# Compression of keys and values: hidden units along the partitions, from stacked token pairs

## The diff under test

The evictions write `kvc` with channels along the partitions and tokens in order, as for the other column groups. At the start of the next stage 16 transfers from SBUF to SBUF make `pairs_`: for each of keys and values and each group, the 64 channels on partitions 0 to 63, and the same moved by one token on partitions 64 to 127. GpSimd clears a fifth group there and puts the position vector into it. TensorE now holds 128 columns of the weight matrix stationary and moves 155 columns (five groups of 31, at a stride of 16 tokens), for each of keys and values, two halves of the hidden units and 16 token pairs. The result has hidden units along the partitions; ScalarE applies Silu to it straight from PSUM. The copies that moved the array by a block, the read-out and the transposes are gone.

```diff
--- before.py
+++ after.py
@@ -2464,7 +2464,7 @@
         gates = sb("gates", [P, TT, 48], n1)
         n2 = ExitStack()
         qT = mixT
-        kvc = sb("kvc", [P, 2, 8, P], n2)
+        kvc = sb("kvc", [P, 4, T], n2)
         gl_done, t_out, gl_w, od_root, od_inv, od_tok, od_tok_set, gates_raw = (
             sem(n) for n in ("gl_done", "t_out", "gl_w", "od_root", "od_inv", "od_tok", "od_tok_set", "gates_raw"))
         inv_h = sb("inv_od", [P, T], n2)
@@ -2479,7 +2479,7 @@
                                                      gain=lambda k: V("mix1", k, 1), flip=flip)
         gl_weights = ring[:, gl % RING, 0:8 * 48].rearrange("p (k n) -> p k n", k=KD)
         with nc.Block() as block:
-            dests = [(qT[:, n, :], 0.125) for n in range(8)] + [(None, 1.0) for n in range(4)]
+            dests = [(qT[:, n, :], 0.125) for n in range(8)] + [(kvc[:, n, :], 1.0) for n in range(4)]
             dests += [(kr[:, n, :], -1.0) for n in range(4)] + [(vtok[:, n, :], 1.0) for n in range(4)]
 
             @block.tensor
@@ -2539,17 +2539,7 @@
                         n = q - 4
                         dst, scale = dests[n]
                         group_done(dve, n // 4)
-                        if 8 <= n < 12:
-                            for half in range(2):
-                                rows = slice(64 * half, 64 * half + 64)
-                                each = bank((n + 4 * flip) % 8)[rows].rearrange("p (n l r) -> p r l n", l=8, r=2)
-                                by = inv_h[rows, :].rearrange("p (n l r) -> p r l n", l=8, r=2)
-                                at = 32 * (2 * (n % 2) + half)
-                                for r in range(2):
-                                    ins = dve.tensor_tensor(kvc[64 * r:64 * r + 64, (n - 8) // 2, :, at:at + 32],
-                                                            each[:, r], by[:, r], ALU.mult)
-                            ins.then_inc(t_out, 1)
-                        elif n < 16:
+                        if n < 16:
                             dve.scalar_tensor_tensor(out=dst, in0=bank((n + 4 * flip) % 8), scalar=scale, in1=inv_h[:, :],
                                                      op0=ALU.mult, op1=ALU.mult).then_inc(t_out, 1)
                         else:
@@ -2570,12 +2560,10 @@
         kcb = sb("kcb", [P, 62], n3)
         vcb = sb("vcb", [P, NG * ND], n3)
         n6 = ExitStack()
-        next_ = sb("next_block", [P, 2, 8, P], n6)
-        raw = sb("hidden_raw", [P, 2, 256], n6)
-        r_done, r_cos, r_sin, r_out, shifted, pos_set = (
-            sem(n) for n in ("r_done", "r_cos", "r_sin", "r_out", "shifted", "pos_set"))
-        h_done, raw_out, h_turn, b_out, hid_out, w2_done = (
-            sem(n) for n in ("h_done", "raw_out", "h_turn", "b_out", "hid_out", "w2_done"))
+        pairs_ = sb("pairs", [P, 2, NG + 1, T], n6)
+        r_done, r_cos, r_sin, r_out, stacked = (sem(n) for n in ("r_done", "r_cos", "r_sin", "r_out", "stacked"))
+        h_done, b_out, hid_out, w2_done = sem("h_done"), sem("b_out"), sem("hid_out"), sem("w2_done")
+        pos_set, pos_clear = sem("pos_set"), sem("pos_clear")
         rope_order = (8, 9, 10, 11, 0, 1, 2, 3, 4, 5, 6, 7)
 
         def unroped(n):
@@ -2587,7 +2575,13 @@
         with nc.Block() as block:
             @block.sync
             def _(sync):
+                for kv in range(2):
+                    for g in range(NG):
+                        src = kvc[64 * (g % 2):64 * (g % 2) + 64, 2 * kv + g // 2, :]
+                        sync.dma_start(pairs_[0:64, kv, g, :], src).then_inc(stacked, 16)
+                        sync.dma_start(pairs_[64:P, kv, g, 0:T - 1], src[:, 1:T]).then_inc(stacked, 16)
                 feed(sync)
+                sync.wait_ge(stacked, 16 * 16)
 
             @block.tensor
             def _(pe):
@@ -2599,26 +2593,23 @@
 
                 for e in range(4):
                     turn(e)
-                def turn_hidden(kv):
-                    pe.wait_ge(raw_out, kv + 1)
-                    for m in range(2):
-                        last = pe.transpose(bank(6 + kv)[:, m * P:(m + 1) * P], raw[:, kv, m * P:(m + 1) * P], ident)
-                    last.then_inc(h_turn, 1)
-
+                pe.wait_ge(pos_set, 2)
                 for kv in range(2):
                     w = take(pe, f"{'kv'[kv]}w1").rearrange("p (l n) -> p l n", l=16)
-                    pe.wait_ge(pos_set, kv + 1)
-                    for l in range(16):
-                        blocks_ = (kvc if l < 8 else next_)[:, kv, l % 8, :]
-                        last = pe.matmul(bank(4 + kv)[:, 0:256], blocks_, w[:, l, :], start=(l == 0), stop=(l == 15))
-                        if l == 15:
-                            last.then_inc(h_done, 1)
-                        if l % 4 == 3:
-                            turn(4 + 4 * kv + l // 4)
-                        if kv == 1 and l == 3:
-                            turn_hidden(0)
-                    used(h_done, kv + 1)
-                turn_hidden(1)
+                    pe.wait_ge(stacked, 16 * 16)
+                    for m in range(2):
+                        b = 4 + 2 * kv + m
+                        for l in range(16):
+                            last = pe.matmul(psum[:, b * 512:b * 512 + 155].rearrange("p (a b) -> p a b", a=NG + 1),
+                                             w[:, l, m * P:(m + 1) * P],
+                                             pairs_[:, kv, :, 2 * l:2 * l + 30 * CMP_STRIDE + 1:CMP_STRIDE],
+                                             start=(l == 0), stop=(l == 15))
+                            if l % 8 == 7:
+                                e = 4 + 4 * kv + 2 * m + l // 8
+                                if l == 15:
+                                    last.then_inc(h_done, 1)
+                                turn(e)
+                    used(h_done, 2 * kv + 2)
                 pe.wait_ge(hid_out, 4)
                 w2 = take(pe, "cw2")[:, 0:256].rearrange("p (v m n) -> p v m n", v=2, m=2)
                 for par in range(2):
@@ -2635,6 +2626,10 @@
 
             @block.gpsimd
             def _(pool):
+                pool.memset(pairs_[:, :, NG, :], 0.0).then_inc(pos_clear, 1)
+                pool.wait_ge(pos_clear, 1)
+                for kv in range(2):
+                    pool.tensor_copy(pairs_[:, kv, NG, 0:32:2], V("pos")).then_inc(pos_set, 1)
                 for e, n in enumerate(rope_order):
                     if n >= 8:
                         pool.wait_ge(r_done, e + 1)
@@ -2651,24 +2646,14 @@
 
             @block.scalar
             def _(act):
-                for kv in range(2):
-                    here = kvc[:, kv, :, :].rearrange("p l n -> p (l n)")
-                    there = next_[:, kv, :, :].rearrange("p l n -> p (l n)")
-                    act.copy(there[:, 8 * P - 1:8 * P], here[:, 0:1])
-                    act.copy(there[:, 0:8 * P - 1], here[:, 1:8 * P]).then_inc(shifted, 1)
-                    act.wait_ge(shifted, kv + 1)
-                    act.copy(kvc[:, kv, :, 31], V("pos", 0, 8))
-                    act.copy(next_[:, kv, :, 31], V("pos", 8, 8)).then_inc(pos_set, 1)
-                for kv in range(2):
-                    act.wait_ge(h_done, kv + 1)
-                    act.copy(raw[:, kv, :], bank(4 + kv)[:, 0:256]).then_inc(raw_out, 1)
-                    act.wait_ge(h_turn, kv + 1)
-                    hidden = bank(6 + kv)[:, 0:256].rearrange("p (m g n) -> p m g n", m=2, g=NG)
-                    act.copy(posb[:, kv, :], hidden[:, :, 0, 31]).then_inc(b_out, 1)
-                    act.wait_ge(b_out, kv + 1)
-                    for m in range(2):
-                        act.activation(hidc[:, kv, m, :, :], hidden[:, m, :, 0:31], ACT.Silu,
-                                       bias=posb[:, kv, m:m + 1], scale=1.0).then_inc(hid_out, 1)
+                for n in range(4):
+                    kv, m = n // 2, n % 2
+                    b = (4 + n) * 512
+                    act.wait_ge(h_done, n + 1)
+                    act.copy(posb[:, kv, m:m + 1], psum[:, b + 124:b + 125]).then_inc(b_out, 1)
+                    act.wait_ge(b_out, n + 1)
+                    act.activation(hidc[:, kv, m, :, :].rearrange("p g n -> p (g n)"), psum[:, b:b + 124],
+                                   ACT.Silu, bias=posb[:, kv, m:m + 1], scale=1.0).then_inc(hid_out, 1)
                 act.wait_ge(w2_done, 1)
                 act.copy(kcb[:, :], psum[:, 4 * 512:4 * 512 + 62])
                 for j in range(4):
```

## The computation

```python
def compress_blocks(x, pos, w1, w2):
    b_sz, t_len, g_sz, d = x.shape
    r = CMP_BLOCK // CMP_STRIDE
    n_cmp = t_len // CMP_STRIDE - r + 1
    ch = x.reshape(b_sz, t_len // CMP_STRIDE, CMP_STRIDE, g_sz, d)
    blk = jnp.concatenate([ch[:, i:i + n_cmp] for i in range(r)], axis=2)
    blk = blk + pos[None, None, :, None, :].astype(x.dtype)
    blk = jnp.moveaxis(blk, 3, 2).reshape(b_sz, n_cmp, g_sz, CMP_BLOCK * d)
    return jax.nn.silu(blk @ w1) @ w2

def nsa_mixer(h, w_in, cmp_pos, cmp_k_w1, cmp_k_w2, cmp_v_w1, cmp_v_w2, w_out):
    ...
    kc_blk = compress_blocks(k_c, cmp_pos, cmp_k_w1, cmp_k_w2).astype(f32)
    vc_blk = compress_blocks(v_c, cmp_pos, cmp_v_w1, cmp_v_w2).astype(f32)
    ...
```

## Where the time went without the edit

| | us |
|---|---|
| time, median of 3 (2533.4 to 2536.36) | 2534.14 |
| time of the profiled execution | 2534.14 |
| span of its profile | 2532.2 |
| TensorE busy | 2344.0 (93%) |
| VectorE busy | 1009.8 (40%) |
| ScalarE busy | 743.1 (29%) |
| GpSimd busy | 160.0 (6%) |

### One profiled run, no edit

How to read it: one execution, slowest core, us unless ns; L and a number is a source line. 1 busy time by engine, 2 the same in 40 slices (tenths; PEclk the granted TensorE clock), 3 DMA queues, 4 the chain that set the end, 5 groups by cost and what they waited for, 6 DMA issues and landing times. The chain is left out here.

```text
span 2532.2 us, 34923 instructions
## 1 busy us (share of the span) xinstructions
PE 2344.0 (93%) x15038; PEld 1784.5 (70%) x15038; DVE 1009.8 (40%) x1696; ACT 743.1 (29%) x1257; POOL 160.0 (6%) x192
## 2 busy tenths in 40 slices
PE   6999999889999999985789999999997998999997
PEld 3545655768888778885767888887874556788885
DVE  2023366343333337554133433423446653442433
ACT  2124211232222224313223322422114552431331
POOL 0003100000000000012000000000023440000000
PEclk8999999799999999986579999998987998999999
DMA  7150013122232113100022222212200004122210
GB/s 300 54 204 34 1 68 133 39 78 90 79 116 100 51 67 128 39 34 3 3 77 90 100 88 87 92 70 100 100 3 1 1 2 166 67 100 100 100 67 33
DMA packets 15849, 194.12 MB, mean 77 GB/s; under 512 B 1744, under 2 KB 2384, under 8 KB 3792
## 3 DMA queue, kind: packets, MB, share of 16 engines
q1 hardware_dynamic: 14544, 187.57, 19.6%
q10 hardware_dynamic: 1152, 4.32, 0.4%
HBM read 189.78 MB, written 2.10 MB: 76 GB/s over the span
## 5 line engine op out<-in xcount | busy, mean ns | idle before, releaser
L1701 DVE TENSOR_TENSOR wsp_mlp<-ring,wsp_mlp 128x1024 fp32r<-128x1024 f32 x128 | 156.9, 1226 | 438.3 <-ACT wsp_mlp L1663 438.3
L1663 ACT CAST wsp_mlp<-ring 128x1024 fp32r<-128x1024 f32 x128 | 134.3, 1049 | 349.5 <-PE psum L1648 345.1
L1645 PE MATMUL psum<-hs_mlp,wsp_mlp 128*128 128x512 f32 x512 | 201.7, 394 | 8.1 <-DVE hs_mlp L1534 8.1
L1645 PE MATMUL psum<-acts_mlp,wsp_mlp 128*128 128x512 f32 x512 | 202.4, 395 | 0.0
L1647 PE MATMUL psum<-hs_mlp,wsp_mlp 128*128 128x512 f32 x512 | 201.3, 393 | 0.0
L1648 PE MATMUL psum<-hs_mlp,wsp_mlp 128*128 128x512 f32 x512 | 201.1, 393 | 0.0
L1648 PE MATMUL psum<-acts_mlp,wsp_mlp 128*128 128x512 f32 x512 | 199.4, 389 | 0.0
L1647 PE MATMUL psum<-acts_mlp,wsp_mlp 128*128 128x512 f32 x512 | 199.3, 389 | 0.0
L1701 DVE TENSOR_TENSOR wsp_ffn<-ring,wsp_ffn 128x1024 fp32r<-128x1024 f32 x66 | 80.9, 1226 | 236.6 <-ACT wsp_ffn L1663 236.6
L427 PE MATMUL psum<-hsev,wspev 128*128 128x512 f32 x672 | 158.1, 398 | 3.9 <-DVE wspev L407 3.9
L427 PEld LDWEIGHTS psum<-hsev,wspev 128*128 128x128 f32 x672 | 129.5, 193 | 32.1 <-DVE wspev L407 4.7
(11 more groups left out here) (435 smaller groups left out, 3963.1 us busy)
## 6 DMA issues: line engine op xcount, KB each, us to landing
ring<-weights SPq DMA_DIRECT2D x85, 2048.0 KB, 8.0
ring<-weights SPq DMA_DIRECT2D x3, 1024.0 KB, 4.8
xT<-xin SPq DMA_DIRECT2D x2, 1024.0 KB, 6.8
cst<-consts ACTq DMA_DIRECT2D x1, 1921.0 KB, 13.7
ring<-weights SPq DMA_DIRECT2D x1, 1280.0 KB, 5.6
mixT<-ctxin ACTq DMA_DIRECT2D x1, 1024.0 KB, 15.4
ring<-weights SPq DMA_DIRECT2D x2, 512.0 KB, 3.5
out<-xT SPq DMA_DIRECT2D x4, 256.0 KB, 2.1
```

The lines of the kernel that those rows point to most:

```text
L1645: pe.matmul(tile_bank(g, j), w_hi, src[:, 0, k0 + i, :], start=(first and i == 0), stop=False)
L1663: act.copy(wsp[:, q % 2, 0, :], raw_view(q)).then_inc(s["w_hi"], 1)
L1701: dve.tensor_tensor(wsp[:, q % 2, 1, :], raw_view(q), wsp[:, q % 2, 0, :].bitcast(F32), ALU.subtract).then_inc(s["w_lo"], 1)
```

## Expected

TensorE was taken to set the pace in the short stage between the odd layer's input projection and its compressed scores. Wait 4.3, clock 1.7 and columns 3.0, less tail 1.0, gave 8.0 us more: 2542 us, between 2537 and 2548.

## Timing with the edit

Change in run time: +0.9%.

With the change the kernel takes 2556.19 us (median, 2554.14 to 2559.82) against 2533.77 us (2532.7 to 2536.36) before: a ratio of 1.009, with a 95% interval of 1.0075 to 1.0104, or 19.0 to 26.4 us. It is slower by 22.4 us; 8 were forecast. The span of the profile grew from 2532.2 to 2554.8 us, by 22.6.

A forecast was written before the change was run, and what follows sets the result against it.

The forecast's parts named there:

- Direction: Whole kernel: slower expected, at a chance of 0.84, against 0.12 for unchanged and 0.04 for faster.
- what was removed, apart from the tail: In the stage before the compressed scores: ScalarE's shift copies and the strided evictions lie off TensorE's path; no saving counted.
- The passes: In the hidden products: 28032 columns instead of 24832 at 0.815 ns each, 2.6 us more, 3 with shorter passes' overhead.
- The wait for the transfers: Before the hidden products: 2 MB in 16 transfers at about 378 GB/s land near 1867.7; TensorE idles about 4.3 us.
- The slow clock behind the wait: After TensorE's new pause: a granted clock of 0.57 for 4 us comes again, a loss of about 1.7 us.
- The shorter tail: After the hidden products: 1.94 us of read-out, transposes and copies becomes about 0.9 us, so 1 us is saved.

## Afterwards

### Why the kernel became slower, and why the forecast was too small

The main cause is the step at which TensorE reads its moving operand. In the products of the hidden units the change moves 155 columns that lie 16 elements (64 bytes) apart in each group, and a pass (each fp32 product runs as two) then takes 0.262 us at full clock. With the same products reading neighbouring columns a pass took 0.134 us, and the whole kernel was 7.3 us slower than the kernel before (2542.03 against 2534.69 us in the same series) instead of 22.4. In the trace, the stage from its first rotation to the second weight matrix shrank from 53.16 to 38.37 us: 14.8 of the 25.8 us by which the change had lengthened it (before it lasted 27.39). The Trainium skill, page SBUF — State Buffer, section Door 1: The DMA port swizzle, says that SBUF is read in lines of 16 bytes and that a line needs two reads for full bandwidth. The trace agrees with that rule: in one kernel that read at four steps, steps of 1 and 2 fp32 elements took 0.135 and 0.142 us a pass, steps of 4 and 8 0.276 and 0.279. The same passage counts a step of four fp32 as free, and there the measurement differs.

Point by point:

- **Direction: right.** A slower kernel was forecast, and what was removed, apart from the tail, did lie off the path. Ahead of VectorE's strided evictions the two kernels are 1.30 us apart in the trace and behind them 1.29, so those bounded nothing; ScalarE's shift copies and position columns were done at 1860.99, ahead of the first hidden product at 1863.38.
- **The passes: this step failed, and it is the main miss.** The prediction priced a column at 0.815 ns, taken from a stage whose moving operand was contiguous, and got 2.6 to 3 us more for 128 passes of 155 columns. Measured, a column took 1.69 ns, and the stretch of the hidden products, from the first of them to ScalarE's first read behind the last, grew from 20.24 to 40.44 us, by 20.2. The number of hidden passes and their columns was right: at a step of one, 128 passes of 0.134 us would be 17.2 us at full clock, against 13.8 for the 64 passes before. The slice's step of `CMP_STRIDE` (16 elements) in the moving operand stands in the diff, but entered no term. A smaller slip made 0.815 ns too low: the 20.24 us were divided by the columns of eight rotations, but hold only 0.2 us of the last one, which starts at 1883.42. Eight passes of 256 columns alone took 1.72 us, 0.84 ns a column; that moves the term by about 0.1 us.
- **The wait for the transfers: mechanism right, size too small.** TensorE was expected to idle 4.3 us, from the final store's 378 GB/s. That store is issued by two queues, reads all 128 partitions and goes to memory outside the core. The 16 transfers within SBUF read and write 64 partitions each, moved about 200 GB/s, were issued 0.64 us apart on one queue, and let TensorE idle 6.60 us. With the transfers left out, the stage in the trace shortened by 7.3 us, to 45.90 (1863.73 to 1909.63). The kernel was then 13.7 us slower than the kernel before instead of 22.4, but the interval of 10.4 to 22.1 us is too wide for the time to show this by itself.
- **The slow clock behind the wait: it came, but cost almost nothing here.** A loss of 1.7 us was forecast. The granted clock was 0.50 for the first 16 passes, yet they took 4.36 us against 4.20 at full clock: at the step of 16 elements the rate hardly followed the clock. Without the wait the stretch of the hidden products took 39.94 us (1868.94 to 1908.88) instead of 40.44, so the slow clock cost about 0.5 us. At a step of one, the first run at half clock took 4.27 us and a later one 2.15: there the forecast loss appears, 2.1 us.
- **The shorter tail: right.** 1 us was forecast, and from ScalarE's first read to the second weight matrix it fell from 1.94 to 0.76 us.

The two losses, 14.8 us for the step and 7.3 for the transfers, were each measured by taking one of them away. They leave 3.7 of the 25.8 us: 3.4 for more columns at a step of one (17.2 against 13.8) and about 2 for the slow clock that shows once the step is gone, less 1.2 from the tail and about 0.2 for the transposes. So the sum closes to about half a microsecond, from one trace of each kernel; no kernel went without both at once. The change's exchange of roles shows no loss: with weights stationary, tokens moving, Silu straight from PSUM and the old contiguous arrays kept, the kernel took 2534.19 us against 2534.69 before in the same series (-5.6 to +4.6 us).

Two things stay open. Issues 0.64 us apart carry 128 KB each, which is those 200 GB/s, so the one queue could set the rate. But the 16 DMA engines were busy 0.91 of the time at 203 GB/s, where the final store kept them busy all the time at 381 GB/s, so the transfers themselves ran slower than the store's; a faster issue would gain at most about a tenth, as an estimate from that share. Whether the 64 partitions or the destination within SBUF made them slow, no run separates. And a step of 16 was a little faster than steps of 4 and 8 (0.262 against 0.276 and 0.279 us); no run shows why.

### What to carry to other kernels

Read the access pattern of the moving operand before pricing a product by its columns: in this kernel fp32 columns 16 bytes or more apart came in at half the rate of contiguous ones at full clock, so the layout that looks wasteful, a strided eviction by an engine that has time, was the cheaper place for the reordering. Price a transfer by a row with the same source, destination, partitions and number of queues, and check what it overlaps with: work that can start only when its stage starts stands on the path unless the stage has as much else to do. Ask of a term for a slow clock whether the instructions behind the pause follow the clock: here those at a step of 16 elements hardly did, and contiguous ones did.

### What the runs showed that was not expected

A pass with a step of 16 elements costs nearly the same at either clock: 4.36 us for 16 passes at a granted clock of 0.50 and 4.20 at 1.00. With a step of 8 it was 0.290 and 0.279 us a pass. Neighbouring columns do follow the clock (4.27 and 2.15 us for 16). And 128 passes that each load new weights for only 128 columns keep up with 64 passes of 256: 0.111 us a pass, 14.3 us in all, against 13.8.
